# Moving the transposes of the probabilities, their copies and the value products by half a point to a point

### Which function is being tuned?

```python
q, k, v, gate = jnp.split(h @ w_in, [...], axis=-1)
q, k = rms_norm(q, q_gain), rms_norm(k, k_gain)
...
s = jnp.einsum('bqhgd,bkhd->bhgqk', qj, kb) * scale + bias        # 128 queries x 256 keys
s = jnp.where(valid, s, -jnp.inf)
m = jnp.maximum(jnp.max(s, axis=-1, keepdims=True), sink)
p = jnp.exp(s - m)
p = p / (jnp.sum(p, axis=-1, keepdims=True) + jnp.exp(sink - m))
return jnp.einsum('bhgqk,bkhd->bqhgd', p, vb)
...
x = x + (o * jax.nn.silu(gate)) @ w_out
```

### Which lines change?

For each block of queries, TensorE's transposes of the probabilities move from a full point to the half point after it, and the products with the values from a half point to the full point after it, where they follow the scores. On ScalarE the copy of the transposed probabilities moves to the next point, and the first fold from point 12 to 13. On VectorE the low part moves to the next point. The same holds for the last unit, in the front of the output projection.

```diff
--- before.py
+++ after.py
@@ -298,7 +298,7 @@
 
         SWA_S = {3: 0, 5: 1, 7: 2, 9: 3}
         SWA_T = {7: 0, 9: 1, 11: 2, 13: 3}
-        SWA_PV = {8: 0, 10: 1, 12: 2, 14: 3}
+        SWA_PV = {9: 0, 11: 1, 13: 2, 15: 3}
 
         def df_keys(j):
 
@@ -657,14 +657,14 @@
             def swa_step(u, g, m):
                 if m == 2:
                     swa_stat(u)
+                if m in SWA_S:
+                    swa_scores(u, g, SWA_S[m])
+                if m in SWA_PV:
+                    swa_values(u, g, SWA_PV[m])
+
+            def swa_half(u, g, m):
                 if m in SWA_T:
                     swa_transpose(u, SWA_T[m])
-                if m in SWA_S:
-                    swa_scores(u, g, SWA_S[m])
-
-            def swa_product(u, g, m):
-                if m in SWA_PV:
-                    swa_values(u, g, SWA_PV[m])
 
             def swa_window(i, g, attend):
                 u, gp = 4 * i + g, window(i, g)[1]
@@ -680,7 +680,7 @@
                 after(pe, q_lo, 2 * u)
                 after(pe, q_sq, u)
                 gemm(T_UNIT + 2 * u, 0, [G[:, 0, :]], PLAIN, query_step,
-                     at_half=(lambda p: swa_product(u - 1, gp, 7 + p)) if attend else None)
+                     at_half=(lambda p: swa_half(u - 1, gp, 7 + p)) if attend else None)
                 if isinstance(u, int) and u == 0:
                     pe.wait_ge(kv_act, 5)
                 after(pe, g_ev, u)
@@ -723,8 +723,10 @@
                     product([G[:, half, :]], half, n, PLAIN, n == 0, n == KC - 1)
                     if half == 0 and n in SWA_REST:
                         swa_step(4 * UNITS - 1, 3, SWA_REST[n])
+                    if half == 0 and n == 0:
+                        swa_half(4 * UNITS - 1, 3, 7)
                     if half == 1 and n + LAG in SWA_REST:
-                        swa_product(4 * UNITS - 1, 3, SWA_REST[n + LAG])
+                        swa_half(4 * UNITS - 1, 3, SWA_REST[n + LAG])
                     if half == 0 and n in (PAIRED, PAIRED + 1):
                         x_transpose(n - PAIRED, n - PAIRED)
 
@@ -1147,9 +1149,9 @@
                     q_split(u)
                 if m == 2:
                     q_rstd(u)
-                if m in SWA_T:
-                    swa_pT(u, SWA_T[m])
-                if m in (12, 15):
+                if m - 1 in SWA_T:
+                    swa_pT(u, SWA_T[m - 1])
+                if m in (13, 15):
                     swa_fold(u, m // 15)
                 if m in SWA_S:
                     swa_evict(u, SWA_S[m])
@@ -1692,8 +1694,8 @@
                     V.scalar_tensor_tensor(out=of(rq[:, 0, :]), in0=of(G[:, 2, 0:2 * NB]), scalar=1.0 / HD,
                                            in1=row_eps[:, :].rearrange("p (j a) -> p j a", a=1).broadcast_to([P, NB, 2]),
                                            op0=ALU.mult, op1=ALU.add).then_inc(q_var, 1)
-                if m in SWA_T:
-                    swa_low(u, SWA_T[m])
+                if m - 1 in SWA_T:
+                    swa_low(u, SWA_T[m - 1])
                 if m - 3 in SWA_S:
                     swa_scale(u, SWA_S[m - 3])
                 if m - 1 in SWA_S:
```

### What did one profiled run look like?

One profiled execution on the slowest core, in us unless ns is written; L12 is line 12 of the kernel. 1 busy time (PEld: TensorE's weight loads), 2 busy tenths in 40 slices (PEclk: granted clock), 3 DMA queues, 4 the chain that ended last, 5 costly groups with the idle time before them and its releaser, 6 DMA issues.

```text
span 1820.4 us, 28377 instructions
## 1 busy us (share of the span) xinstructions
PE 1787.2 (98%) x9849; PEld 1512.1 (83%) x9849; DVE 997.4 (55%) x2449; ACT 892.3 (49%) x2072; POOL 55.1 (3%) x80
## 2 busy tenths in 40 slices
PE   7999999999999999999999999999999999999999
PEld 5788888888877888898888988889888898977887
DVE  5467767676775333564645646465564655653221
ACT  4466767666675223444545445453544535453221
POOL 1100100010001000000000000000000000000000
PEclk9999999999999999999999999999999999999999
DMA  6433333333324444322322222222222222223553
GB/s 191 126 93 97 96 100 95 102 94 91 94 82 128 138 134 138 101 78 65 90 80 75 84 65 82 83 67 79 80 72 80 73 82 79 78 65 103 134 138 86
DMA packets 298734, 173.73 MB, mean 95 GB/s; under 512 B 16304, under 2 KB 287216, under 8 KB 298640
## 3 DMA queue, kind: packets, MB, share of 16 engines
q1 hardware_dynamic: 282000, 151.28, 29.1%
q0 software_dynamic: 15568, 20.37, 4.8%
q10 hardware_dynamic: 1088, 1.08, 0.3%
HBM read 156.86 MB, written 14.66 MB: 94 GB/s over the span
## 4 chain that ended last, share of the span: by engine, by line
PE 93%; DVE 3%; ACT 2%; issue 1%; DMA 1%; SPq 0%; ACTq 0%; DVEq 0%
PE G L527 79%; PE S L848 1%; PE G L638 1%; PE O L924 1%; PE O L866 1%; PE S L895 1%; PE S L628 1%; DMA mixed<-in_x 1%; PE S L627 1%; PE G L809 1%; PE G L652 1%; PE G L613 1%; PE T L638 1%; DVE wl L1526 1%; PE S L913 1%
## 5 line engine op out<-in xcount | busy, mean ns | idle before, releaser
L527 PE MATMUL G<-xh,wh 128*128 128x512 f32 (+1 forms) x2624 | 877.7, 366 | 2.3 <-issue 1.5
L527 PE MATMUL G<-xl,wh 128*128 128x512 f32 (+1 forms) x2624 | 842.6, 353 | 0.0
L527 PE MATMUL G<-xh,wl 128*128 128x512 f32 (+1 forms) x2624 | 839.3, 352 | 0.0
L527 PEld LDWEIGHTS G<-xh,wh 128*128 128x128 f32 x2624 | 463.7, 189 | 76.9 <-issue 10.9
L527 PEld LDWEIGHTS G<-xh,wl 128*128 128x128 f32 x2624 | 460.5, 189 | 69.5
L527 PEld LDWEIGHTS G<-xl,wh 128*128 128x128 f32 x2624 | 460.7, 188 | 60.9 <-issue 4.5
L1526 DVE TENSOR_TENSOR wl<-raw,wh 128x512 fp32r<-128x512 f32 x528 | 354.6, 688 | 268.3 <-ACT wh L1003 266.2
L1003 ACT ACTIVATE wh<-raw 128x512 fp32r<-128x512 f32 x528 | 315.9, 620 | 98.7 <-PE G L527 79.2
L1379 ACT ACTIVATE att<-att,st 128x144 f32<-128x144 f32 (+3 forms) x64 | 36.9, 577 | 119.8 <-DVE wmeta L1971 68.5
L1106 ACT ACTIVATE p<-S,rq 128x256 f32<-128x256 f32 (+1 forms) x128 | 50.3, 445 | 46.4 <-PE S L628 45.0
L1116 ACT ACTIVATE p<-p,st 128x256 f32<-128x256 f32 (+1 forms) x128 | 61.2, 478 | 0.0
(11 more groups left out here) (259 smaller groups left out, 1801.6 us busy)
## 6 DMA issues: line engine op xcount, KB each, us to landing
raw<-in_w_in SPq DMA_DIRECT2D x112, 512.0 KB, 4.0
raw<-in_swa_w_in SPq DMA_DIRECT2D x64, 512.0 KB, 8.7
raw<-in_swa_w_out SPq DMA_DIRECT2D x32, 512.0 KB, 4.3
raw<-in_w_out SPq DMA_DIRECT2D x32, 512.0 KB, 4.4
raw<-in_w_in POOLq DMA_DIRECT2D x8, 1024.0 KB, 7.5
rel_rows<-mixed POOLq DMA_DIRECT2D x16, 383.0 KB, 19.6
mixed<-in_x SPq DMA_DIRECT2D x4, 1024.0 KB, 12.3
raw<-in_swa_w_in SPq DMA_DIRECT2D x4, 1024.0 KB, 8.2
```

The costliest lines, as they stand in the source:

```text
L527: mm = pe.matmul(d, w[:, slot, k, :], v[:, k, a:b], start=(first and n == 0), stop=(last and n == 2))
```

### What were the times without the change?

| | |
|---|---|
| time, median of 3 | 1824.39 us (1821.81 to 1825.39) |
| the profiled execution: time, span | 1822.06 us, 1820.4 us |
| PE busy | 1787.2 us (98%) |
| VectorE (DVE) busy | 997.4 us (55%) |
| ScalarE (ACT) busy | 892.3 us (49%) |
| chain that ended last, by engine | PE 93%, DVE 3%, ACT 2% |

### What did the forecast say?

It took TensorE to bound the first block, with a tight attention loop beside it; interval growths of 1.0, 2.6 and 1.3 us plus about 1 for the last product, about 5.9 per unit, 88 over 15 units, gave 1912 us, range 1878 to 1935.

### Did it help?

New time over old: 1.0445, so slower.

The changed kernel takes 1904.53 us (median; 1903.57 to 1905.83) against 1823.35 us of the kernel before (1821.81 to 1825.39): ratio 1.0445, 95% interval 1.0427 to 1.0463. That is 81 us more. The operations are the same, 28377 instructions in both profiles. The page after: engines' busy time with its share of the span, then the chain that ended last.

A forecast was written before the change was run, and what follows sets the result against it.

The forecast's parts named there:

- The loop beside TensorE was tight: Attention loop, first block: steps between second and third transposes fill the 4.25 us between their starts, hidden by busy TensorE.
- Copy and low part become part of the loop: Attention loop: copy and low part, which ran beside evictions and exponentials, now follow them, ahead of the next scaling.
- Two gate functions at one point and one at another lie in the loop: ScalarE: the moved copy also follows two gate functions at point 9, 0.6 us each, and one at point 11.
- The sum: Per unit: second interval about 2.6 us more, first 1.0, third 1.3, last product about 1; about 5.9, 88 over 15 units.
- The interval that the prediction worked out: Second to third transposes in a unit: 6.7 to 6.9 us against 4.25, about 2.6 more.
- the last product's wait: End of each unit: the last product waits about 1 us more behind the output on VectorE.
- TensorE idle meanwhile: Attention units: TensorE stands idle during the added time, about 5.9 us per unit, 88 over 15 units.
- The case that the prediction set against itself: ScalarE and VectorE run far enough ahead, copies never wait, end-of-block stalls go: about 1818 us; faster by over 0.2% given 0.04.
- The stalls at the end of the block: End of block: the later transposes remove these stalls if the copies never wait, for about 1818 us.

### Why was the prediction right, and where its terms were off?

The main cause is ScalarE's order. With the copy of the transposed probabilities one point later and nothing else changed, the kernel took 1908.56 us, against 1821.39 for the kernel before in the runs beside it, and 1904.53 with the whole change. The copy then stands behind an eviction, two exponentials and, in the middle of a unit, gate functions; VectorE's low part waits for the copy; the scaling that the next transposes need stands behind the low part. What had run side by side became one loop, with TensorE waiting in it.

The steps of the prediction, one by one:

- **The loop beside TensorE was tight, though TensorE was busy 24.95 of 25 us: right.** TensorE's busy time hid it. In the kernel before, the scaling that the third transposes of a unit need ended at 136.43 (start and duration in the row below), and the transposes began at 136.54:

```profile
136.08 0.35 DVE L1652 TENSOR_SCALAR p<-p,st 128x256 f32<-128x256 f32 x1
```

In the changed kernel this loop, and not TensorE's work, set the pace: 18 extra matmuls, 2.32 us, in each of 15 units left it at 1903.96 us.

- **Copy and low part become part of the loop: right.** With TensorE's part alone, copies and low parts in the old order, the kernel took 1824.86 us, 1.0010 of before (1.0000 to 1.0019). The Trainium skill (TensorE: Matmul & The Clock Gate, section "Architectural detail: the array is 16× 32×32, not 1× 128×128") states that the queues of ScalarE and VectorE are strictly first in, first out. The trace agrees: the copy for the second block of queries had its input ready at 140.80 and started at 144.18, after the eviction, exponentials and gate functions queued before it.
- **Two gate functions at one point and one at another lie in the loop: right.** Moved behind the copy they gave back 28.6 us, to 1875.94, of which 26.4 lie in the first 15 units. In the changed kernel they had held the copies back by 1.18 and 0.52 us per unit, 25.5 us in 15 units.
- **The sum: 5.9 us per unit forecast, 80.5 / 15 = 5.4 measured.** The terms, from starts in one unit of each trace. In the unit after that starts at 125 us the clock fell to half behind the second product (last section), which stretches one interval and shortens the next ones; the unit at 571 us kept the clock at 1.00, and shows the terms without it:

| stretch | before | after | more | after, unit at 571 us | more | forecast |
|---|---|---|---|---|---|---|
| second scores to first transposes | 124.88 to 128.32 | 130.90 to 135.36 | 1.02 | 576.96 to 581.42 | 1.02 | 0 |
| first to second transposes | to 132.29 | to 140.14 | 0.81 | to 586.19 | 0.80 | 1.0 |
| second to third | to 136.54 | to 147.33 | 2.94 | to 592.91 | 2.47 | 2.6 |
| third to fourth | to 140.46 | to 152.10 | 0.85 | to 597.85 | 1.02 | 1.3 |
| fourth to its product | to 143.04 | to 154.87 | 0.19 | to 600.94 | 0.51 | 1.0 |
| to the next unit's statistics | to 148.37 | to 159.65 | -0.55 | to 605.70 | -0.57 | 0 |

The interval that the prediction worked out, 6.7 to 6.9 us from the second transposes to the third, is 6.72 in the unit at 571 us (586.19 to 592.91), and 7.19 where the clock fell:

```profile
586.19 0.66 PE L638 MATMUL G<-mats,p 128*128 128x128 f32 x4
...
592.91 0.66 PE L638 MATMUL T<-mats,p 128*128 128x128 f32 x4
```

The first and last rows of the table, put at nothing, are 0.45 to 0.47 together; that fits the new places of the transposes and products in the program, and was not tested apart. **The most mis-sized term is the last product's wait**, forecast at about 1 us: its stretch grew by 0.19 in the one unit, and by 0.51 in the other, where the wait itself was 0.36. With only the low part and the first fold a point later, that wait was 1.20 to 1.23 us per unit, and the kernel took 1850.61 us; but the later copy moves the fold ahead of the last copy, and the output half is already under way when the last low part becomes ready. Taking each part's cost from the old schedule and adding them overstated the whole by some 0.5 us a unit; that it was no more is in part luck, since the two rows put at nothing brought 0.45 us of the 1.1 us that the other terms had too much.

- **TensorE idle meanwhile: right in kind.** Waits at the products made 50 us of the 81 (47.8 and 2.2). The rest is not idle in the records: TensorE's busy time in the 15 units rose from 433.35 to 461.81 us with the same operations. Slower matmuls in the units whose clock fell are part of it (30.86 us in such a unit, 29.70 in the one without a fall); why even the latter is above the 28.94 us of a unit before stays open. The case that the prediction set against itself, that the two other engines run far enough ahead for the copies never to wait, fell: ScalarE is busy 47% of the span and still was late in every unit.
- **The stalls at the end of the block**, which the later transposes were to remove in that case, were 6.6 us before; with TensorE's part alone 4.7 us of them stayed, and the kernel's time did not fall (1824.86).

### What carries over to other kernels?

When one engine looks 100% busy, list the loop through the other engines from one of its steps to the next and compare its length with the period: in the kernel before, the transposes began 0.11 us after the scaling that they need, so nearly all that was put into the loop showed in the time. In an engine's queue, put a short instruction that others wait for ahead of longer work when its input is due first; moving its consumer later is no reason to queue it behind that work. Here TensorE's part of the change alone cost next to nothing (1824.86 us), and the copy queued later alone 87 us (1908.56). The Trainium skill (Perfetto Trace Analysis, section "Optimization Strategy") says that the same gap repeating, on the engine that should be saturated, can mean that SBUF or PSUM has no room for the next tile. Here it meant something else: the same 2.67 us gap in each of 15 units came with unchanged buffers, and was gone with the copy back at its old place in ScalarE's queue.

### What was not expected of the hardware?

After the 2.67 us wait that the second value product has in each unit, TensorE's granted clock fell to half, 1.2 GHz, for some three microseconds. Windows of 1 us of the changed kernel (the clock is the third column from the end):

```profile
145.00:146.00 1.00, 0.46 (x4) 0.46 (x4) 0.93 (x4) 0.28 (x1) 0.00 (x0) 1.00 0.00 0
146.00:147.00 1.00, 1.00 (x6) 0.82 (x5) 0.93 (x5) 0.00 (x0) 0.00 (x0) 0.59 0.06 16
147.00:148.00 1.00, 1.00 (x6) 0.80 (x5) 1.00 (x5) 0.77 (x4) 0.00 (x0) 0.50 0.00 0
148.00:149.00 1.00, 1.00 (x4) 0.86 (x3) 0.21 (x1) 1.00 (x5) 0.84 (x2) 0.50 0.00 0
149.00:150.00 1.00, 1.00 (x5) 0.78 (x4) 0.27 (x1) 1.00 (x3) 1.00 (x2) 0.71 0.45 122
```

Of the 15 units, 14 had such a fall; the unit at 571 us had none (1.00) and was as long, 34.24 us. Only in one did time go with it: in the unit at 536 us the clock was down already when the product began at 556.44 (0.89 from 555 to 556 us, 0.50 from there to 562, 0.70 from 562 to 563), about twice as long as in the unit of these windows. There the fourth transposes began 1.62 us after the scaling that they need (0.37 in the unit of the windows), and the unit took 35.17 us. With the gate functions queued behind the copy no wait in the 15 units was over 1.49 us, and all of them stayed at 1.00. So a clock that falls inside a stretch that another loop sets was nearly free here, and a busier TensorE there (30.86 us of a unit with the fall, 29.70 without) says little about work.
